# Recurrent channels of a hybrid block relaid by heads, gate products on 64-row halves of the array

## The chip, the cores and the metric

The kernel runs on all 8 cores of one Trainium2 chip, each core with its own two sequences of the batch. A time is the device time of the slowest core, in microseconds (us). The profile shown is of core 1, the slowest of that execution. PE is TensorE, DVE is VectorE, ACT is ScalarE, POOL is GpSimd, SP is SyncE.

## What is computed

```python
h = rmsnorm(x, g_norm) * (1 + scale) + shift
z = h @ w_in                      # B, C, V, G of mixer A; rg_v, rg_g; m_a, m_b
u = causal_conv3(sc_c * sc_v)
y_a = (sc_b * u * silu(sc_g)) @ sc_w_out
v = causal_conv4(rg_v)            # 1280 channels = 16 heads x 80
vh = v.reshape(bn, s, 16, 80)
r = sigmoid(einsum('bshd,hde->bshe', vh, w_a) + b_a)
i = sigmoid(einsum('bshd,hde->bshe', vh, w_x) + b_x)
a = exp(-8 * r * softplus(-lam))
state_t = a_t * state_{t-1} + sqrt(1 - a_t**2) * (i * v)_t
y_b = (state * silu(rg_g)) @ rg_w_out
merged = sigmoid(m_a + b0) * y_a + sigmoid(m_b + b1) * y_b
out = rmsnorm(x + gate * (merged @ w_out), g_final)
```

x is 16 x 2048 x 1024 in float32. The gates r and i are block-diagonal: each of the 16 heads multiplies its 80 channels by an 80 x 80 matrix, once for r and once for i.

## The kernel before

A core walks 8 tiles of 512 positions (four tiles to a sequence). Channels lie on the 128 partitions and positions along the free axis, so the recurrence is one scan along a row. All products are bf16 with 512 columns, summed in PSUM. Seven banks are handed out in strict turn: a group of matmuls gets the next bank, and waits until the group seven places before it has been read out.

The order of TensorE's work is written by hand as strings of items. A and B are products of mixer A, R a block of 128 recurrent channels (`rv`, and its gate branch `rg`), G the head gates of such a block (`br` for r, `bi` for i), Z the merge gates, Y the two output projections (`ya` of 8 matmuls, `yb` of 10), O the last projection. From tile 2 on each tile has a mixed stage (`MIXR`: R and G of this tile with Z and Y of the one before) and a stage without gates (`MIXA`). The other engines do not follow a string. `Plan.run_clock` walks the items with 0.2155 us to a matmul, and each small operation is sorted at the end time of its item plus an entry of the table `LAG`; each engine then runs its list strictly in order.

With 128 channels to a block and 80 to a head, heads straddle blocks. `gate_pieces` therefore gives each gate of a block two matmuls over all 128 rows: one on the block itself (L752), and one on the neighbour's channels (L760), whose operand is a neighbour's `vb`, or `cmb`, a tile that DVE puts together from the halves of both neighbours (L1112). So G is four matmuls for two banks. Around it, for each block:

- ACT copies `rv` into `rbuf` and starts the convolution in `vbuf` (`rb`, `vi`), DVE adds three taps (`c2`, `c1`, `c0`, L1096), and ACT rounds the result to bf16 (`vb`, L923), which G reads;
- ACT takes tanh of the two banks (`tr` L931 and `ti` L937) and two exponentials (`ea`, `e2`); after each second block `rt` (L957) does two square roots, with a load of the function table before and after;
- DVE does `tim`, `tiw`, the scan and `prg`, which `yb` reads a tile later.

In the first two tiles the weights come as float32 from HBM and are rounded on the way, by DMAs that POOL issues (`wada`, `wall`, `wm`, L1257, and `wg`, L1242); later tiles read bf16 copies (`wsc`).

## Time and profile before

| | us |
|---|---|
| two timed runs | 1478.73 and 1715.63 (median 1597.18) |
| profiled execution | 1476.17 |
| its span on core 1, first to last instruction | 1474.3 |
| spans of the 8 cores | 1458.0 to 1474.3 |
| granted clock of the cores | 0.991 to 0.994 |
| PE, DVE, ACT, POOL busy | 1398.5, 1012.5, 872.6, 265.9 |

The profiled execution has 1.9 us outside its span and lies 2.6 us under the lower of the two timed runs. The matmul rows give 379 ns as the length of one matmul, though in a stream one starts each 216 ns: the records overlap, and a busy sum of PE counts covered time once.

### The profile page before, as it was taken

What the parts mean: (1) busy time and instruction counts of PE and PEld (TensorE: products, weight loads), DVE (VectorE), ACT (ScalarE), POOL (GpSimd) and SP (SyncE); (2) the same over time, 40 slices, a digit from 0 to 9 for tenths busy, and PEclk for the clock granted to TensorE, in tenths of its full rate; (3) what the DMA queues carried; (4) which work ended last, traced back from release to release, by engine and by line L of the source; (5) the groups of instructions that cost most, each with busy time, mean ns of one, the idle gap of its engine ahead of it and who ended that gap; (6) DMA issues with size and microseconds to landing.
All of it is one profiled execution on the core that took longest, in us unless ns stands there. A gap on an engine that the chain in (4) does not pass through costs nothing.

```text
span 1474.3 us, 23806 instructions; the slowest of 8 cores (1458.0 to 1474.3 us)
## 1 busy us (share of the span) xinstructions
PE 1398.5 (95%) x6624; PEld 636.6 (43%) x6624; DVE 1012.5 (69%) x1535; ACT 872.6 (59%) x1313; POOL 265.9 (18%) x552
## 2 busy tenths in 40 slices
PE   0899999889999999999999999999999999999996
PEld 0444444334444444444444444444444444444442
DVE  3366886668687666787577875878667875777514
ACT  3337887665687347864588446874488645873211
POOL 2111012221223011220112101220012211220013
PEclk9999999899999999999999999999999999999998
DMA  9999777798999963468433863358533774435511
GB/s 199 187 175 183 209 155 141 127 227 233 249 199 240 294 229 119 147 171 278 155 124 144 245 201 129 127 173 257 177 134 131 204 257 148 146 121 175 204 61 71
DMA packets 64720, 263.50 MB, mean 179 GB/s; under 512 B 21712, under 2 KB 21840, under 8 KB 45264
## 3 DMA queue, kind: packets, MB, share of 16 engines
q1 hardware_dynamic: 52608, 215.59, 43.4%
q0 software_dynamic: 11408, 44.30, 19.7%
q10 hardware_dynamic: 576, 2.10, 0.5%
q8 instruction: 56, 0.92, 0.2%
q14 instruction: 72, 0.59, 0.2%
HBM read 262.76 MB, written 39.32 MB: 205 GB/s over the span
## 4 chain that ended last, share of the span: by engine, by line
PE 85%; DMA 5%; issue 3%; ACT 3%; DVE 2%; POOL 1%; SPq 0%; DVEq 0%; another core or an unknown queue 0%; POOLq 0%; ACTq 0%
PE bank L674 58%; PE bank L782 9%; PE bank L774 7%; PE bank L818 6%; PE bank L760 2%; PE bank L752 2%; DMA sgb_s<-x 2%; DMA ring_s<-wm 1%; DMA ring_s<-wsc 1%; PE bank L728 1%; DMA xb_s<-x 1%; PE pst L711 0%; PE bank L808 0%; ACT sgb_s L840 0%; DVE vbuf_s L1096 0%
## 5 line engine op out<-in xcount | busy, mean ns | idle before, releaser
L674 PE MATMUL bank<-hT_s,ring_s 128*128 128x512 bf16 x4096 | 905.6, 380 | 10.3 <-DMA ring_s<-wm 7.7
L674 PEld LDWEIGHTS bank<-hT_s,ring_s 128*128 128x128 bf16 x4096 | 400.6, 98 | 496.1 <-issue 17.5
L1096 DVE SCALAR_TENSOR_TENSOR vbuf_s<-rbuf_s,cst_s,vbuf_s 128x512 f32<-128x512 f32 x240 | 179.8, 749 | 117.1 <-ACT vbuf_s L906 82.8
L782 PE MATMUL bank<-prg_s,ring_s 128*128 128x512 bf16 x640 | 148.6, 379 | 1.3 <-DVE prg_s L1149 1.3
L1314 POOL TENSOR_TENSOR merged_s<-ubuf_s,gbuf_s 128x512 bf16<-128x512 f32 x64 | 88.7, 1386 | 191.9 <-DVE gbuf_s L1160 191.8
L818 PE MATMUL bank<-wout_s,merged_s 128*128 128x512 bf16 x484 | 109.2, 379 | 1.3 <-POOL merged_s L1314 1.3
L864 ACT ACTIVATE pbuf_s<-bank 128x512 f32<-128x512 f32 x64 | 38.1, 596 | 115.3 <-PE bank L674 110.1
L774 PE MATMUL bank<-pa_s,ring_s 128*128 128x512 bf16 x448 | 105.8, 379 | 0.0
L1136 DVE TENSOR_TENSOR_SCAN trb_s<-ab_s,hst_s,tib_s 128x512 f32<-128x512 f32 x80 | 102.5, 1281 | 4.8 <-DVE hst_s L1130 0.2
L875 ACT ACTIVATE ubuf_s<-pbuf_s,prm_s 128x512 f32<-128x512 f32 x64 | 51.8, 809 | 83.1 <-DVE pbuf_s L1052 83.1
L782 PEld LDWEIGHTS bank<-prg_s,ring_s 128*128 128x128 bf16 x640 | 62.6, 98 | 77.0 <-issue 1.7
L893 ACT ACTIVATE rbuf_s<-bank 128x512 f32<-128x512 f32 x80 | 47.5, 594 | 81.5 <-PE bank L674 81.5
L1117 DVE SCALAR_TENSOR_TENSOR tib_s<-tib_s,vbuf_s 128x512 f32<-128x512 f32 x80 | 56.5, 706 | 52.9 <-ACT tib_s L937 52.7
L970 ACT ACTIVATE ubuf_s<-bank,prm_s 128x512 f32<-128x512 f32 x64 | 43.9, 686 | 71.0 <-PE bank L674 60.8
L1282 POOL COPY haloA_s<-pbuf_s 128x2 f32<-128x2 f32 x64 | 21.3, 333 | 346.0 <-DVE pbuf_s L1052 346.0
L923 ACT ACTIVATE vb_s<-vbuf_s 128x512 bf16<-128x512 f32 x80 | 50.1, 626 | 42.3 <-DVE vbuf_s L1096 41.5
L987 ACT ACTIVATE xb_s<-vbuf_s 128x1024 bf16<-128x1024 f32 x28 | 29.6, 1057 | 73.2 <-DVE vbuf_s L1198 58.6
L818 PEld LDWEIGHTS bank<-wout_s,merged_s 128*128 128x128 bf16 x484 | 47.1, 98 | 57.9 <-issue 1.8
L1306 POOL COPY hst_s<-trb_s 128x1 f32<-128x1 f32 x80 | 20.8, 260 | 284.3 <-DVE trb_s L1136 284.2
L1124 DVE TENSOR_TENSOR tib_s<-tib_s,trb_s 128x512 f32<-128x512 f32 x80 | 56.7, 709 | 20.8 <-ACT trb_s L957 20.8
L970 ACT ACTIVATE gbuf_s<-bank,prm_s 128x512 f32<-128x512 f32 x64 | 43.9, 686 | 41.9 <-PE bank L674 41.9
L1052 DVE TENSOR_TENSOR pbuf_s<-bank,pbuf_s 128x512 f32<-128x512 f32 x64 | 43.8, 684 | 34.5 <-PE bank L674 31.9
(138 smaller groups left out, 1754.4 us busy)
## 6 DMA issues: line engine op xcount, KB each, us to landing
ring_s<-wsc SPq DMA_DIRECT2D x82, 1024.0 KB, 7.0
ring_s<-wsc SPq DMA_DIRECT2D x48, 1088.0 KB, 5.2
xb_s<-x SPq DMA_DIRECT2D x59, 512.0 KB, 6.5
ring_s<-wm POOLq DMA_DIRECT2D x16, 1088.0 KB, 14.3
...
```

The costliest lines, as they stand in the source:

```text
L674: ins = e.matmul(bk(key)[:, :], lhsT=w[:, o:o + 128], rhs=hT[i % 2][:, kc, :], start=(kc == 0), stop=(kc == 7))
L774: ins = e.matmul(bk(key)[:, :], lhsT=w[:, o:o + 128], rhs=pa_of(i)[:, kc, :], start=(kc == 0), stop=(kc == 7))
L782: ins = e.matmul(bk(key)[:, :], lhsT=w[:, o:o + 128], rhs=prg[:, i % 2, kc, :], start=(kc == 0), stop=(kc == NRC - 1))
L818: ins = e.matmul(bk(key)[:, :], lhsT=merged[:, kc, s * 128:(s + 1) * 128], rhs=wout[:, kc, hh * 512:(hh + 1) * 512], start=(kc == 0), stop ...
L875: e.activation(out=ubuf[n % 2][:], in_=pbuf[n % 2][:, 2:2 + TT], func=AF.Identity, scale=prm[:, Q_SCW + 3 * j + 2:Q_SCW + 3 * j + 3], bias ...
L923: e.activation(out=vb[n % 4][:], in_=vbuf[:, n % 4, :], func=AF.Copy).then_inc(made["vb"], 1)
L970: e.activation(out=(ubuf if a else gbuf)[j % 2][:], in_=bk(key)[:, :], func=AF.Tanh, scale=0.5, bias=prm[:, q0:q0 + 1]).then_inc(evac_of(k ...
L1096: e.scalar_tensor_tensor(out=vbuf[:, n % 4, :], in0=rbuf[n % 2][:, t:t + TT], scalar=cst[:, C_RGW + 4 * j + t:C_RGW + 4 * j + t + 1], in1= ...
L1117: e.scalar_tensor_tensor(out=tib[n % NG][:], in0=tib[n % NG][:], scalar=1.0, in1=vbuf[:, n % 4, :], op0=ALU.add, op1=ALU.mult).then_inc(ma ...
L1124: e.tensor_tensor(out=tib[n % NG][:], in0=tib[n % NG][:], in1=trb[n % NG][:], op=ALU.mult).then_inc(made["tiw"], 1)
L1136: e.tensor_tensor_scan(out=trb[n % NG][:], data0=ab[n % NG][:], data1=tib[n % NG][:], initial=hst[:, j:j + 1], op0=ALU.mult, op1=ALU.add). ...
L1314: e.tensor_tensor(out=merged[:, j, :], in0=ubuf[j % 2][:], in1=gbuf[j % 2][:], op=ALU.add).then_inc(made["mg"], 1)
```

## The change

The 1280 recurrent channels are put in another order, in the columns of `w_in`, the rows of `rg_w_out` and all per-channel constants (`rg_channels`). Each half of 8 heads has five blocks. Blocks 1 to 4 hold the first 64 channels of two heads, one head on partitions 0 to 63 and one on 64 to 127. Block 0 holds the tails, 16 channels of each of the 8 heads, four heads on each half of the partitions.

A gate product then needs only rows of one half. Each matmul of G contracts 64 rows, and they come in pairs: rows 0 to 63 into bank `bx`, rows 64 to 127 into bank `by`. A pair uses two 64-row halves of the array. A block of heads takes two pairs, the tail block five: 13 pairs for each five blocks, in place of 20 matmuls. The weights put r and i of a head on the two halves of its bank, crosswise: `bx` has r of the lower head at 0 to 63 and its i at 64 to 127, `by` the reverse.

What goes with it:

- `tr` and `ti` become two ACT instructions of 64 partitions each, since their inputs lie in two banks.
- `cmb` is gone; `vb` moves from ACT to DVE (L1108 of the new file), with 7 buffers in place of 4, since the tail block is read by all five gate products of its half. `vbuf` gets 5 buffers.
- The items R carry other pairs of groups (`R_GROUPS`), the tail block first, and its gates last (`G_ORDER`).
- The clock counts 2.6 matmuls for a G in place of 4 (`WIDE`), and `LAG` has other numbers.
- `wg` is 128 x 3328 in place of 128 x 5120.

```diff
-WIDE = {"ya": 8, "yb": 10, "br": 2, "bi": 2}
+WIDE = {"ya": 8, "yb": 10, "bx": 1.3, "by": 1.3}
...
+R_GROUPS = [(n, HALF * h + r) for h in range(2) for n, r in (("rv", 0), ("rv", 1), ("rg", 1), ("rv", 2), ("rg", 2), ("rv", 3), ("rg", 3),
+                                                            ("rv", 4), ("rg", 4), ("rg", 0))]
+G_ORDER = [HALF * h + r for h in range(2) for r in (1, 2, 3, 4, 0)]
...
-                near = NEAR[j]
-                e.wait_ge(made["vb"], max(10 * i + max(near + [j]) + 1, n + 1) if len(near) == 1 else n + 1)
-                for g, name in enumerate(("br", "bi")):
-                    key = (name, i, j)
-                    emptied(e, key)
-                    e.matmul(bk(key)[:, :], lhsT=wg[:, g, 2 * j, :], rhs=vb[n % 4][:], start=True, stop=False)
...
-                for g, name in enumerate(("br", "bi")):
-                    key = (name, i, j)
-                    e.matmul(bk(key)[:, :], lhsT=wg[:, g, 2 * j + 1, :], rhs=other[:], start=False, stop=True).then_inc(full_of(key), 1)
+                e.wait_ge(made["vb"], 10 * i + (b if r else HALF * h + 4) + 1)
+                w0, first = 13 * h, HALF * h
+                if r:
+                    terms = [(w0 + r - 1, vb_of(i, b)), (w0 + 4 + r - 1, vb_of(i, first))]
+                else:
+                    terms = [(w0 + 9 + p, vb_of(i, first + 1 + p)) for p in range(4)] + [(w0 + 8, vb_of(i, first))]
+                kx, ky = ("bx", i, g), ("by", i, g)
+                emptied(e, kx)
+                emptied(e, ky)
+                for m, (w, v) in enumerate(terms):
+                    on, off = m == 0, m == len(terms) - 1
+                    ins_x = e.matmul(bk(kx)[:, :], lhsT=wg[0:64, w, :], rhs=v[0:64, :], start=on, stop=off)
+                    ins_y = e.matmul(bk(ky)[:, :], lhsT=wg[64:128, w, :], rhs=v[64:128, :], start=on, stop=off)
+                ins_x.then_inc(full_of(kx), 1)
+                ins_y.then_inc(full_of(ky), 1)
...
-                e.activation(out=trb[n % NG][:], in_=bk(("br", i, j))[:, :], func=AF.Tanh, scale=0.5,
-                             bias=prm[:, Q_RBA + j:Q_RBA + j + 1]).then_inc(evac_of(("br", i, j)), 1)
+                e.activation(out=trb[n % NG][0:64, :], in_=bk(("bx", i, g))[0:64, :], func=AF.Tanh, scale=0.5,
+                             bias=prm[0:64, Q_RBA + b:Q_RBA + b + 1])
+                e.activation(out=trb[n % NG][64:128, :], in_=bk(("by", i, g))[64:128, :], func=AF.Tanh, scale=0.5,
+                             bias=prm[64:128, Q_RBA + b:Q_RBA + b + 1]).then_inc(made["tr"], 1)
```

On PE, the ninth and tenth gate products of tile 3 near the end of its mixed stage, before. L752 and L760 are the gates, L774 `ya`, L782 `yb`, L674 a product of `hT`.

```order
L752 MATMUL bank5<-vb2_s,wg_s 128x512
L752 MATMUL bank6<-vb2_s,wg_s 128x512
L760 MATMUL bank5<-cmb2_s,wg_s 128x512
L760 MATMUL bank6<-cmb2_s,wg_s 128x512
L674 MATMUL bank0<-hT0_s,ring3_s 128x512 x8
L674 MATMUL bank1<-hT0_s,ring3_s 128x512 x8
L752 MATMUL bank2<-vb3_s,wg_s 128x512
L752 MATMUL bank3<-vb3_s,wg_s 128x512
L760 MATMUL bank2<-vb2_s,wg_s 128x512
L760 MATMUL bank3<-vb2_s,wg_s 128x512
L774 MATMUL bank4<-pa_s,ring3_s 128x512 x8
L782 MATMUL bank5<-prg_s,ring3_s 128x512 x10
```

The same engine after, from one pair into the tenth product (the tail block's) to the same `yb`. L764 works on rows 0 to 63, L765 on rows 64 to 127.

```order
L765 MATMUL bank3<-vb2_s,wg_s 128x512
L764 MATMUL bank2<-vb3_s,wg_s 128x512
L765 MATMUL bank3<-vb3_s,wg_s 128x512
L764 MATMUL bank2<-vb4_s,wg_s 128x512
L765 MATMUL bank3<-vb4_s,wg_s 128x512
L764 MATMUL bank2<-vb0_s,wg_s 128x512
L765 MATMUL bank3<-vb0_s,wg_s 128x512
L781 MATMUL bank4<-pa_s,ring3_s 128x512 x8
L789 MATMUL bank5<-prg_s,ring3_s 128x512 x10
```

The banks fall as before, two to a gate product; the ninth product still fills banks 5 and 6, and `yb` still takes bank 5 seven groups later. What stands on either side of a gate product is a full-height matmul.

On ACT at the same place, before: `tr` and `ti` of the eighth gate product (banks 1 and 2), then `ea`, `e2`, the two square roots, and `tr`, `ti` of the ninth (banks 5 and 6).

```order
L840 ACTIVATE sgb_s,stat_s<-xb2_s 128x1024
L840 ACTIVATE sgb_s,stat_s<-xb0_s 128x1024
L931 ACTIVATE trb1_s<-bank1,prm_s 128x512
L937 ACTIVATE tib1_s<-bank2,prm_s 128x512
L945 ACTIVATE ab1_s<-trb1_s,prm_s 128x512
L950 ACTIVATE trb1_s<-trb1_s,prm_s 128x512
L957 ACTIVATE trb0_s<-trb0_s,prm_s 128x512
L957 ACTIVATE trb1_s<-trb1_s,prm_s 128x512
L931 ACTIVATE trb2_s<-bank5,prm_s 128x512
L937 ACTIVATE tib2_s<-bank6,prm_s 128x512
```

And after (L932 and L934 are the halves of `tr`, L939 and L941 those of `ti`, L961 the square roots):

```order
L932 ACTIVATE trb1_s<-bank1,prm_s 64x512
L934 ACTIVATE trb1_s<-bank2,prm_s 64x512
L939 ACTIVATE tib1_s<-bank1,prm_s 64x512
L941 ACTIVATE tib1_s<-bank2,prm_s 64x512
L949 ACTIVATE ab1_s<-trb1_s,prm_s 128x512
L954 ACTIVATE trb1_s<-trb1_s,prm_s 128x512
L932 ACTIVATE trb2_s<-bank5,prm_s 64x512
L934 ACTIVATE trb2_s<-bank6,prm_s 64x512
L961 ACTIVATE trb0_s<-trb0_s,prm_s 128x512
L961 ACTIVATE trb1_s<-trb1_s,prm_s 128x512
L939 ACTIVATE tib2_s<-bank5,prm_s 64x512
L941 ACTIVATE tib2_s<-bank6,prm_s 64x512
```

The last read of bank 5 was the first instruction behind the square roots; it is still the first behind them, but two halves of `tr` now stand ahead of the roots.

## Rows read from the trace of the kernel before

**Rows 1.** Page, parts 1 and 4: the span, the engines' busy time, the chain by engine.

```profile
span 1474.3 us, 23806 instructions; the slowest of 8 cores (1458.0 to 1474.3 us)
...
PE 1398.5 (95%) x6624; PEld 636.6 (43%) x6624; DVE 1012.5 (69%) x1535; ACT 872.6 (59%) x1313; POOL 265.9 (18%) x552
...
PE 85%; DMA 5%; issue 3%; ACT 3%; DVE 2%; POOL 1%; SPq 0%; DVEq 0%; another core or an unknown queue 0%; POOLq 0%; ACTq 0%
```

**Rows 2.** Busy time by stretch; last columns granted clock, DMA share, GB/s.

```profile
0.00:100.00 100.00, 57.00 (x390) 29.48 (x391) 43.43 (x112) 34.14 (x54) 19.41 (x47) 0.98 0.98 186
100.00:362.00 262.00, 244.72 (x1133) 109.28 (x1132) 194.99 (x288) 179.36 (x266) 50.07 (x110) 0.97 0.85 184
362.00:1388.00 1026.00, 1024.72 (x4772) 465.38 (x4771) 748.03 (x1099) 643.33 (x968) 176.28 (x378) 1.00 0.59 185
```

**Rows 3.** Waits of PE: what for, us in total, times, longest.

```profile
PE bank L688 <- DMA ring_s<-wada: 24.2, 2, 23.3
PE pst L711 <- DVE sgb_s L1026: 13.7, 1, 13.7
PE bank L674 <- DMA ring_s<-wm: 7.7, 2, 7.3
```

**Rows 4.** Timeline of PE, tile 3, the end of its mixed stage.

```profile
620.76 0.59 PE L752 MATMUL bank<-vb_s,wg_s 128*128 128x512 bf16 x2
621.19 0.59 PE L760 MATMUL bank<-cmb_s,wg_s 128*128 128x512 bf16 x2
621.62 1.89 PE L774 MATMUL bank<-pa_s,ring_s 128*128 128x512 bf16 x8
...
625.50 0.59 PE L752 MATMUL bank<-vb_s,wg_s 128*128 128x512 bf16 x2
...
632.41 0.38 PE L782 MATMUL bank<-prg_s,ring_s 128*128 128x512 bf16 x1
```

**Rows 5.** Groups of instructions: busy, mean ns of one, idle before.

```profile
L1149 DVE TENSOR_TENSOR prg_s<-trb_s,sgb_s 128x512 bf16<-128x512 f32 x80 | 54.9, 686 | 5.4 <-DVE trb_s L1136 5.4
...
L931 ACT ACTIVATE trb_s<-bank,prm_s 128x512 f32<-128x512 f32 x80 | 54.5, 682 | 3.5 <-PE bank L760 0.9 <-DVE prg_s L1149 0.9
...
L923 ACT ACTIVATE vb_s<-vbuf_s 128x512 bf16<-128x512 f32 x80 | 50.1, 626 | 42.3 <-DVE vbuf_s L1096 41.5
...
L752 PE MATMUL bank<-vb_s,wg_s 128*128 128x512 bf16 x160 | 47.6, 379 | 0.0
...
L1112 DVE COPY cmb_s<-vb_s 64x512 bf16<-64x512 bf16 x96 | 41.4, 431 | 37.7 <-ACT vb_s L923 36.3
...
L760 PE MATMUL bank<-cmb_s,wg_s 128*128 128x512 bf16 x96 | 28.6, 379 | 1.3 <-DVE cmb_s L1112 1.3
...
L760 PE MATMUL bank<-vb_s,wg_s 128*128 128x512 bf16 x64 | 19.0, 379 | 0.0
```

**Rows 6.** Weight loads of PE (PEld) and matmuls around a stop in tile 1.

```profile
268.34 0.14 PEld L674 LDWEIGHTS bank<-hT_s,ring_s 128*128 128x128 bf16 x2 [7.74 <-issue]
```

```profile
268.37 0.58 PE L674 MATMUL bank<-hT_s,ring_s 128*128 128x512 bf16 x1 [7.27 <-DMA ring_s<-wm]
```

**Rows 7.** Timeline of PE where transposes stand between matmuls.

```profile
336.02 0.61 PE L711 MATMUL pst<-ident_s,sgb_s 128*128 128x128 bf16 x8
336.47 0.81 PE L674 MATMUL bank<-hT_s,ring_s 128*128 128x512 bf16 x3
```

**Rows 8.** Busy time of the mixed stage of tile 3, columns as in rows 2.

```profile
532.90:634.80 101.90, 101.90 (x474) 46.19 (x473) 69.64 (x103) 75.07 (x112) 18.66 (x35) 1.00 0.40 142
```

**Rows 9.** Timeline of ACT, the same end of the mixed stage.

```profile
624.26 0.67 ACT L931 ACTIVATE trb_s<-bank,prm_s 128x512 f32<-128x512 f32 x1
624.83 0.68 ACT L937 ACTIVATE tib_s<-bank,prm_s 128x512 f32<-128x512 f32 x1
...
628.28 1.33 ACT L957 ACTIVATE trb_s<-trb_s,prm_s 128x512 f32<-128x512 f32 x2
...
630.93 0.69 ACT L931 ACTIVATE trb_s<-bank,prm_s 128x512 f32<-128x512 f32 x1
```

More of the change, by code:

```diff
@@ L34, with heads_of, rg_channels @@
 P_A0, P_R0, P_M0, NPIECE = 0, 8, 13, 21
+HALF = NRC // 2
+R_GROUPS = [(n, HALF * h + r) for h in range(2) for n, r in (("rv", 0), ("rv", 1), ("rg", 1), ("rv", 2), ("rg", 2), ("rv", 3), ("rg", 3),
+                                                            ("rv", 4), ("rg", 4), ("rg", 0))]
+G_ORDER = [HALF * h + r for h in range(2) for r in (1, 2, 3, 4, 0)]
+G_AT = {b: g for g, b in enumerate(G_ORDER)}
+NGP = 2 * (2 * 4 + 5)
+def heads_of(h, p):
+    return 8 * h + 2 * p, 8 * h + 2 * p + 1
+def rg_channels(b):
+    h, r = divmod(b, HALF)
+    if r:
+        return np.concatenate([np.arange(HD * hd, HD * hd + 64) for hd in heads_of(h, r - 1)])
+    return np.concatenate([np.arange(HD * heads_of(h, p)[side] + 64, HD * heads_of(h, p)[side] + HD) for side in range(2) for p in range(4)])
 def piece_columns():
@@ L460, in build_nc, with v_slot, v_before, v_of @@
             hta[it[1:]] = acc
-    cmb_val, acc = {}, 0
-    for i_ in range(NT):
-        for j_ in range(NRC):
-            for jj_ in (j_ + 1, j_ - 1):
-                if jj_ in CMB_SLOT:
-                    acc += 1
-                    cmb_val[(i_, jj_)] = acc
-    cmb_prev = {}
-    order_ = sorted(CMB_SLOT)
-    for i_ in range(NT):
-        for n_, jj_ in enumerate(order_):
-            if n_ >= 3:
-                cmb_prev[(i_, jj_)] = (i_, order_[n_ - 3])
-            elif i_:
-                cmb_prev[(i_, jj_)] = (i_ - 1, order_[n_ + 3])
+    def v_slot(i, b):
+        return (2 * i + b // HALF + b % HALF) % NV
+    def v_before(i, b):
+        n = 10 * i + b - (9 if b % HALF == 4 else 4)
+        return 10 * (n // 10) + G_AT[n % 10] if n >= 0 else None
+    def v_of(i, b):
+        return vbuf[:, v_slot(i, b), :]
+    def vb_of(i, b):
+        return vb[(10 * i + b) % NVB]
+    def gates_done(e, n):
+        i, b = divmod(n, 10)
+        filled(e, ("by", i, HALF * (b // HALF) + 4))
     def tail_at(i, j):
@@ L603, in agenda @@
                 elif engine == "sp" and it[1] == 0:
-                    put(end[("bi", 0, 7)] + 12.0, "row")
+                    put(end[("by", 0, 7)] + 12.0, "row")
                 elif engine == "sp":
@@ L621, in agenda @@
                     if i:
-                        put(max(free_at, end[("bi", 0, 7)] + 12.0 if i == 2 else 0.0), "xP", i, s)
+                        put(max(free_at, end[("by", 0, 7)] + 12.0 if i == 2 else 0.0), "xP", i, s)
                     done[k] = (at[it] if i else 40.0) + 3.4
@@ L746, in pe_program @@
+                if (i, g) == (0, 0):
                     e.wait_ge(wg_in, 16)
-                near = NEAR[j]
-                e.wait_ge(made["vb"], max(10 * i + max(near + [j]) + 1, n + 1) if len(near) == 1 else n + 1)
-                for g, name in enumerate(("br", "bi")):
-                    key = (name, i, j)
-                    emptied(e, key)
-                    e.matmul(bk(key)[:, :], lhsT=wg[:, g, 2 * j, :], rhs=vb[n % 4][:], start=True, stop=False)
-                if len(near) == 1:
-                    other = vb[(10 * i + near[0]) % 4]
-                else:
-                    other = cmb[CMB_SLOT[j]]
-                    e.wait_ge(made["cmb"], cmb_val[(i, j)])
@@ L1103, in dve_program @@
                                        op1=ALU.mult).then_inc(evac_of(("rg", i, j)), 1)
[L1104 to L1112 removed]
             elif op == "tim":
[L1114 to L1117 removed]
+                i, g = args
+                n, b = 10 * i + g, G_ORDER[g]
+                drained(e, ("by", i, g))
+                e.scalar_tensor_tensor(out=tib[n % NG][:], in0=tib[n % NG][:], scalar=1.0, in1=v_of(i, b), op0=ALU.add,
                                        op1=ALU.mult).then_inc(made["tim"], 1)
@@ L1144, in dve_program @@
                     slot_done(e, lent_last[5])
[L1145 to L1146 removed]
+                b = G_ORDER[j]
+                if i == 2 and b in (2, 6):
+                    e.wait_ge(out_p[b // 4], 16)
                 e.wait_ge(made["scan"], n + 1)
[L1148 to L1149 removed]
+                drained(e, ("rg", i, b))
+                e.tensor_tensor(out=prg[:, i % 2, b, :], in0=trb[n % NG][:], in1=sgb[:, n % NSG, :], op=ALU.mult).then_inc(made["prg"], 1)
             elif op == "ya":
@@ L1425, in _host_layout @@
     w_in = np.asarray(inp["w_in"][0], f)
-    cols = np.concatenate([np.arange(c, c + 128) for pc in piece_columns() for c in pc])
+    cols = np.concatenate([c for pc in piece_columns() for c in pc])
+    chan = np.stack([rg_channels(b) for b in range(NRC)])
     wall = _pieces(w_in[:, cols])
```

214 lines of the change are left out of this document (95 added, 119 removed).

## The prediction

> **What bounds the kernel now.** I read the page's busy shares first, then the chain, then stretches, then the waits of the engine that came out on top. PE is busy 1398.5 of 1474.3 us, and it carries 85% of the chain that ended last [rows 1]. The stretches say where the rest is [rows 2]. In the first 100 us PE is busy 57.0; from 100 to 362 us, the rest of tiles 0 and 1, it lacks 17.3 of 262; from 362 to 1388 us it lacks 1.3 of 1026. Its waits are all early: 24.2 us for the conditioning weights, 13.7 for the first normalised rows, 7.7 for `wm` [rows 3]. So over six of eight tiles the time is the number of matmuls times their step, and nothing else. The step comes from the timeline: from 620.76 to 632.41 us stand 54 matmuls of 512 columns (4, 8, 10, 4, 16, 4 and 8), 11.65 us, or 0.2157 us each [rows 4]. The 379 ns of a matmul row is its latency; in a stream 163 ns of that lies beside the next. Whatever takes a step from PE in those tiles gains its full 0.2157 us, provided that no other engine becomes late.
>
> **PE, streaming.** The gate products were 320 matmuls (160, 96 and 64) [rows 5], 320 x 0.2157 = 69.0 us. The changed kernel issues 26 pairs in a tile, 208 pairs in all, 416 matmuls on half the rows. If the two of a pair run side by side, a pair costs one step: 44.9 us, a gain of 24.2. (A block of heads goes from 0.86 to 0.43 us, a tail block from 0.86 to 1.08.) If they run one behind the other it is 89.7 us, a loss of 20.7. No row of before shows a matmul on half the array, so both ends stay; I take side by side, since the two touch neither a common row of the array nor a common bank.
>
> The Trainium skill, "TensorE: Matmul & The Clock Gate", Part 3, reports concurrent matmuls for row tiles, with 3.07 times the speed for four tiles of 32 rows; that is the end I take, but it is no row here.
>
> **PE, going from full height to halves and back.** Each gate product stands between full-height matmuls; only the last two of tile 0 are neighbours. That makes 79 islands and 158 changes. The trace has no such change. The lower bound is nothing: transposes between matmuls start and end without a gap, eight in 0.45 us [rows 7]. The upper bound is a full stop: the next matmul waits until the one before has ended, 379 - 216 = 163 ns, and then for its first weights, which at a real stop begin 30 ns ahead of their matmul [rows 6]. That is 0.193 us a change, 30.5 us in all. Neither row is near the thing itself (the transposes keep all 128 rows, the stop had 7.3 us of idle ahead of it), so I take the middle: 0.097 us, 15.3 us in all. It is the largest uncertain term, and it lies bare on the path, since PE has no idle time to hide it. A gate product of heads then costs 0.43 + 0.19 = 0.62 us against 0.86, a tail block 1.27.
>
> The Trainium skill, "TensorEngine Tiling (Array Packing)", Key Properties, says that changing the tiling mode, not just the tile, drains the TensorE. It speaks against this change, and taken at its word it makes the term 30.5 in place of 15.3 us; that is my third case below.
>
> **The early tiles.** Fifteen of the 80 gate products stand before 268 us, where PE then waits 7.3 us for a `wm` transfer [rows 6]. What PE gains ahead of that may only lengthen the wait: at most 15 x 0.302 = 4.5 us is lost there. But the slot that the transfer fills is given free by PE itself, and the gate weights are 1.7 in place of 2.6 MB on a DMA that is 98% busy up to 100 us [rows 2]. So between 0 and 4.5 us; I take 1.
>
> **ACT.** `tr` and `ti` become four instructions. I price a half at a whole one, since a row's length goes with its 512 columns. Successive ones start 0.57 us apart [rows 9], so each G costs 1.14 us more. `vb` leaves ACT, 0.63 us a block [rows 5]. In the mixed stage ACT goes from 75.1 us [rows 8] by +11.4 and -6.3 to about 80 of about 100: 80% full, not the bound. Beside PE it costs nothing, except where a bank is wanted at once. That place is the ninth gate product. It fills bank 5, and `yb` wants bank 5 seven groups later, at 632.41 [rows 4]. Before, its last reader starts at 630.93 [rows 9] and is done 0.8 us ahead. Now that reader, a half of `ti`, is behind four more instructions (two more for the eighth product, the two halves of its own `tr`), 2.3 us, less the 0.6 of a `vb`; and `yb` itself comes some 0.3 us earlier. It would be 1.2 us late. Against it, the two long squares just ahead are now sorted before one merge gate, where ACT had idle time, and that alone could take the 1.2 back. So 0 to 1.2 us in each of tiles 2 to 7, 0 to 7 us; I take 2.
>
> **DVE and the rest.** DVE loses 96 half copies at 431 ns, 41.4 us, and gets 80 roundings of 128x512 float32 to bf16. The nearest rows are that copy and the product that writes bf16 from float32, 686 ns [rows 5]: 34 to 55 us, so -7 to +14 us on an engine that is busy 69.6 of 101.9 us in the mixed stage [rows 8]. Off the path: 0. The only one waiting is G for `vb`, and it stands more than 80 matmuls, over 17 us, behind the `rv` that it needs in the mixed stage (64, or 13.8 us, in tile 0). The wait of G for `cmb`, 1.3 us in all [rows 5], goes, and I count it as nothing since it lies ahead of the `wm` stop. The new buffers are enough: each is written again long after the gate product that read it.
>
> **The sum.** -24.2 + 15.3 + 1 + 2 = -5.9 us, against the profiled execution's own 1476.2: **1470 us**. With each term at its best end it is 1452, at its worst 1494. The two timed runs shown are 1478.7 and 1715.6, and their median of 1597.2 describes neither; my figure is for an execution like the lower one and the profiled one. A measurement of this kernel can tell about 2% from no change, 29.5 us: below 1446.7 is faster, above 1505.7 slower. Even the whole streaming gain, 24.2 us or 1.6%, stays inside that.
>
> **Rivals.**
>
> *Changes cost next to nothing.* If weights of a half can be loaded under the full-height matmul ahead as now, only 3 us remain of the 15: 1476.2 - 24.2 + 3 + 3 = 1458, from 1452 to 1462. For it: the transposes [rows 7].
>
> *Each change is a full stop.* 1476.2 - 24.2 + 30.5 + 1 + 2 = 1485.5, 1480 to 1496: the gain is eaten where it is made. For it: the 163 ns of latency that a stream hides are there in every matmul row, and a change must at least have nothing left in the rows it takes.
>
> *The halves do not overlap*, so the change does not do what it says. The place is the second matmul of each pair; the price is 0.2157 us for each of 208 pairs if fully serial. With x the extra time of a pair, the kernel is slower than before from x = 5.9 / 208 = 28 ns on, and by over 2% from (29.5 + 5.9) / 208 = 170 ns. Fully serial with the middle price of changes: 1476.2 + 20.7 + 15.3 + 3 = 1515, 1500 to 1530. Against it: weights are no limit, as their load is 98 ns under a step of 216, and two would still fit.
>
> *ACT is late in the whole mixed stage*, not at one bank. At 80% full with order fixed, each gate product could hold its banks 1 us too long, and the group seven places on would wait; 60 products of tiles 2 to 7 at 0.5 us give 30 us, 1500. Against it: ACT waits for PE again and again, which is room.
>
> **How the numbers follow.** The forecast's own case (1462 to 1480) has 0.50, cheap changes 0.18, full stops 0.17, no overlap 0.10, ACT late 0.05. The range is to hold 8 in 10: from 1455, into the cheap case, to 1498, past all of the full-stop case and short of the serial one. Faster by over 2% is ruled out by the size of the gain except for something I do not see: 0.02. Slower by over 2% is nearly all of the serial case and some of the late ACT: 0.11. The rest, 0.87, is within 2%.
>
> **What the profile after would show.** Right: two gate matmuls starting within some tens of ns of each other, and the next pair 0.216 us later. From the first gate matmul of a head block to the next full-height one some 0.6 us, with the surplus as a gap at either end. The mixed stage at about 100.8 us in place of 101.9 (40 steps, 8.63 us, become 26 steps and 20 changes, 5.61 + 1.94), and the stage without gates unchanged at 69.0. ACT's 320 halves near 0.68 us each. Bank 5 at `yb` waited for by up to 1.2 us. Wrong: if pairs start 0.2 us apart, the serial case; if gaps before or behind the gates are under 0.03 or near 0.19 us, the cheap or the full-stop case; if PE waits for ACT at many banks, the last.

## The result and the profile after

The changed kernel took 1488.4 us (median of 11 runs, from 1486.25), the kernel before 1479.9 on the same chip (10 runs, from 1477.74). The ratio is **1.0058, 95% interval 1.0047 to 1.0069**: slower by 0.6%, where 0.4% faster was forecast. By the 2% that I allowed the measurement it is no difference, but the interval leaves out 1, and 1488 is 18 us off my 1470: inside my range of 1455 to 1498, on the wrong side of the kernel before. The profiled run took 1489.6 us, its slowest core 1487.8. A few runs, of either kernel, had one half of the chip disturbed; the ratios here leave them out.

Page of the changed kernel, parts 1 and 4, against [rows 1]:

```profile
span 1487.8 us, 23738 instructions; the slowest of 8 cores (1469.6 to 1487.8 us)
...
PE 1388.8 (93%) x6589; PEld 613.2 (41%) x6720; DVE 1033.9 (69%) x1519; ACT 940.5 (63%) x1393; POOL 282.5 (19%) x552
...
PE 80%; DMA 9%; ACT 4%; issue 4%; DVE 2%; POOL 1%; DVEq 0%; ACTq 0%; POOLq 0%; SPq 0%
```

PE's records lack 131 of its 6720 matmuls on this core, so the 10 us less of busy time mean little: on the six cores with complete records it is 1392 to 1400 us, against 1394 to 1399 before. ACT is busy 68 us more, DVE 21. Busy time by stretch, against [rows 2]:

```profile
0.00:100.00 100.00, 55.28 (x375) 28.95 (x381) 42.58 (x110) 32.59 (x52) 23.07 (x49) 0.95 0.99 191
100.00:362.00 262.00, 233.62 (x1079) 99.32 (x1099) 191.26 (x275) 191.79 (x279) 51.25 (x106) 0.97 0.78 173
362.00:1388.00 1026.00, 1013.23 (x4746) 445.84 (x4841) 763.25 (x1083) 696.26 (x1031) 186.12 (x377) 1.00 0.60 184
```

From 100 to 362 us PE now lacks 28.4 us, 11 more than before (10 more in the mean of the eight cores). The waits of PE, against [rows 3]:

```profile
PE bank L679 <- DMA ring_s<-wm: 8.7, 3, 7.1
PE bank L825 <- POOL merged_s L1317: 5.0, 1, 5.0
PE bank L789 <- DVE prg_s L1152: 4.9, 1, 4.9
...
PE bank L679 <- DMA ring_s<-wsc: 2.7, 1, 2.7
PE bank L789 <- ACT tib_s L939: 2.7, 5, 0.6
...
PE bank L764 <- DVE vb_s L1108: 2.0, 1, 2.0
PE bank L679 <- DVE sgb_s L1113: 2.0, 1, 2.0
```

Since the cores differ by up to 18 us I took marks that all eight have, the first matmul of a tile's first and of its last gate product, from each core's timeline of PE, and the mean of the eight cores. In tile 0 the last two gate products stand together, and the mark is the start of the ninth. "0 to 1" is the way from the last gate of tile 0 to the first of tile 1. The rows from e7 on belong to experiments below (us; the end is the mean span):

```
                      start gates0 0 to 1 gates1 1 to 2 gates2 2 to 3 tile3  end
before                115.6   82.1   24.4   85.9   65.0   76.1   98.6 170.9 1468.1
after                 116.0   80.8   33.0   86.0   69.8   74.9  102.4 170.8 1480.4
e7  whole tanh        115.7   78.3   30.2   86.7   67.1   75.3  101.4 170.0 1469.4
e13 whole, old delays 114.9   80.3   27.6   86.4   68.6   75.0  100.9 170.0 1470.1
e16 new order alone   115.0   81.7   27.9   87.4   64.5   76.5  100.0 170.9 1473.6
e1  old delays        113.9   85.0   32.5   85.7   71.5   74.8  103.4 175.0 1505.2
```

The mean end is 12.3 us later. The ways 0 to 1, 1 to 2 and 2 to 3 lost 8.6, 4.8 and 3.8 us, 17.2 together; the gates of the same tiles gained 2.4. A steady tile, where I had forecast -1.1, gained 0.1, and from tile 3 to the end it is 2.9 in all. So tile 3 starts 15.2 us later.

### The profile page after: what moved, and what is told of

Its sections match the earlier page's. It is cut to its first block, busy times and chain, and to the rows that moved or that the text cites. A ratio compares the mean times of both kernels' runs of the same rounds, so it can differ in the third digit from the quotient of the medians.

```text
span 1487.8 us, 23738 instructions; the slowest of 8 cores (1469.6 to 1487.8 us)
## 1 busy us (share of the span) xinstructions
PE 1388.8 (93%) x6589; PEld 613.2 (41%) x6720; DVE 1033.9 (69%) x1519; ACT 940.5 (63%) x1393; POOL 282.5 (19%) x552
## 4 chain that ended last, share of the span: by engine, by line
PE 80%; DMA 9%; ACT 4%; issue 4%; DVE 2%; POOL 1%; DVEq 0%; ACTq 0%; POOLq 0%; SPq 0%
PE bank L679 56%; PE bank L789 8%; PE bank L825 6%; PE bank L781 6%; DMA ring_s<-wada 3%; DMA ring_s<-wm 3%; PE bank L764 3%; DMA xb_s<-x 2%; DMA ring_s<-wsc 1%; ACT trb_s L934 1%; ACT L961 0%; ACT trb_s L961 0%; PE bank L815 0%; ACT ab_s L949 0%; ACT L939 0%
## 5 line engine op out<-in xcount | busy, mean ns | idle before, releaser
L1100 DVE SCALAR_TENSOR_TENSOR vbuf_s<-rbuf_s,cst_s,vbuf_s 128x512 f32<-128x512 f32 x240 | 184.5, 777 | 52.5 <-ACT vbuf_s L913 41.1
L1317 POOL TENSOR_TENSOR merged_s<-ubuf_s,gbuf_s 128x512 bf16<-128x512 f32 x64 | 94.4, 1476 | 184.3 <-DVE gbuf_s L1163 184.1
L825 PE MATMUL bank<-wout_s,merged_s 128*128 128x512 bf16 x482 | 112.2, 386 | 5.8 <-POOL merged_s L1317 5.0
L1113 DVE SCALAR_TENSOR_TENSOR sgb_s<-sgb_s,bank 128x512 f32<-128x512 f32 x80 | 54.0, 681 | 67.8 <-ACT sgb_s L923 67.5
L923 ACT ACTIVATE sgb_s<-bank 128x512 f32<-128x512 f32 x80 | 47.4, 594 | 50.0 <-PE bank L679 49.4
L974 ACT ACTIVATE ubuf_s<-bank,prm_s 128x512 f32<-128x512 f32 x64 | 44.1, 689 | 54.8 <-PE bank L679 50.8
L1157 DVE SCALAR_TENSOR_TENSOR ubuf_s<-ubuf_s,bank 128x512 f32<-128x512 f32 x64 | 43.7, 683 | 45.6 <-PE bank L781 45.2
L1119 DVE SCALAR_TENSOR_TENSOR tib_s<-tib_s,vbuf_s 128x512 f32<-128x512 f32 x80 | 68.5, 856 | 5.4 <-ACT tib_s L941 5.4
```

What stands on the lines that cost most here:

```text
L825: ins = e.matmul(bk(key)[:, :], lhsT=merged[:, kc, s * 128:(s + 1) * 128], rhs=wout[:, kc, hh * 512:(hh + 1) * 512], start=(kc == 0), stop ...
L1100: e.scalar_tensor_tensor(out=v_of(i, j), in0=rbuf[n % 2][:, t:t + TT], scalar=cst[:, C_RGW + 4 * j + t:C_RGW + 4 * j + t + 1], in1=v_of(i, ...
L1113: e.scalar_tensor_tensor(out=sgb[:, n % NSG, :], in0=sgb[:, n % NSG, :], scalar=1.0, in1=bk(("rg", i, j))[:, :], op0=ALU.add, op1=ALU.mult ...
L1119: e.scalar_tensor_tensor(out=tib[n % NG][:], in0=tib[n % NG][:], scalar=1.0, in1=v_of(i, b), op0=ALU.add, op1=ALU.mult).then_inc(made["tim ...
L1317: e.tensor_tensor(out=merged[:, j, :], in0=ubuf[j % 2][:], in1=gbuf[j % 2][:], op=ALU.add).then_inc(made["mg"], 1)
```

## What PE does with halves

Timeline of PE of the changed kernel, tile 3, against [rows 4]; columns: start, duration, engine, line, operation, count:

```profile
638.53 2.32 PE L789 MATMUL bank<-prg_s,ring_s 128*128 128x512 bf16 x10
640.79 0.39 PE L764 MATMUL bank<-vb_s,wg_s 64*128 64x512 bf16 x1
640.79 0.39 PE L765 MATMUL bank<-vb_s,wg_s 64*128 64x512 bf16 x1
641.01 0.38 PE L764 MATMUL bank<-vb_s,wg_s 64*128 64x512 bf16 x1
641.02 0.38 PE L765 MATMUL bank<-vb_s,wg_s 64*128 64x512 bf16 x1
641.32 3.63 PE L679 MATMUL bank<-hT_s,ring_s 128*128 128x512 bf16 x16
```

The two matmuls of a pair start within 10 ns, the next pair 0.22 us later, and the full-height one 0.31 us after the second pair. The last full-height one before (the tenth of the row at 638.53) starts 9 x 0.216 = 1.94 us on, at 640.47, so the pair comes 0.32 us behind it. A change thus costs 0.31 or 0.32 less a step of 0.216: 0.10 us, either way. Two kernels put this on a longer ruler.

**e4: each gate product issues its first pair twice more.** The repeated results are overwritten; the output stays that of the change.

```
+ w, v = terms[0]
+ e.matmul(bk(kx)[:, :], lhsT=wg[0:64, w, :], rhs=v[0:64, :], start=True, stop=True)
+ e.matmul(bk(ky)[:, :], lhsT=wg[64:128, w, :], rhs=v[64:128, :], start=True, stop=True)
+ (the same two once more)
```

> The changed kernel; each gate product issues its first pair three times (the sums are started anew, so the result is the same). 160 more pairs, no more changes between full height and halves. If the halves of a pair run side by side as the trace of the change shows (starts 0 to 10 ns apart, next pair 0.215 us later), the steady tile grows by 20 x 0.2157 = 4.3 us less what hides in the 0.6 us wait of yb: 170.8 becomes 174.5 to 175.1.

One run: 1511.4 us. From the first gate of a steady tile to its last (nine more gate products) it takes 78.5 in place of 74.6 us: 18 pairs more, 18 x 0.2157 = 3.88 us. A pair costs one step, and no more. (A steady tile took 174.4 us, 0.1 under what I had expected.)

**e5: as e4, with one full-height matmul between the two repeated pairs.**

```
+ e.matmul(bk(kx)[:, :], lhsT=wg[:, w, :], rhs=v[:, :], start=True, stop=True)
```

> As the run with two more pairs, with one full-height matmul between them (its sum is thrown away): one matmul and two more changes per gate product. The trace of the change shows 0.105 us extra on either side of a gate product. If that is the price of a change between tile shapes, wherever it is, the steady tile is 10 x (0.2157 + 2 x 0.105) = 4.3 us longer than with two more pairs, about 179. If the 0.105 us comes from something else at the edge of a gate product (semaphore waits, bank checks), the additional matmul costs only 2.2 us a tile.

One run: 1539.3 us. Its timeline of PE:

```profile
925.59 0.39 PE L763 MATMUL bank<-vb_s,wg_s 64*128 64x512 bf16 x1
925.60 0.39 PE L764 MATMUL bank<-vb_s,wg_s 64*128 64x512 bf16 x1
925.91 0.39 PE L765 MATMUL bank<-vb_s,wg_s 128*128 128x512 bf16 x1
926.24 0.39 PE L766 MATMUL bank<-vb_s,wg_s 64*128 64x512 bf16 x1
926.24 0.39 PE L767 MATMUL bank<-vb_s,wg_s 64*128 64x512 bf16 x1
926.46 0.38 PE L770 MATMUL bank<-vb_s,wg_s 64*128 64x512 bf16 x1
```

The gates of a tile go from 78.5 to 82.4 us: nine times one step and two changes, so a change costs (3.9 / 9 - 0.216) / 2 = 0.11 us. The first two terms of my sum, -24.2 and +15.3 us, hold. The loss is on the other engines.

## What ACT does with halves

Timeline of ACT of the changed kernel, tile 0, against [rows 9]:

```profile
201.82 0.81 ACT L882 ACTIVATE ubuf_s<-pbuf_s,prm_s 128x512 f32<-128x512 f32 x1
202.52 0.67 ACT L932 ACTIVATE trb_s<-bank,prm_s 64x512 f32<-64x512 f32 x1
203.21 0.68 ACT L934 ACTIVATE trb_s<-bank,prm_s 64x512 f32<-64x512 f32 x1
203.91 0.68 ACT L939 ACTIVATE tib_s<-bank,prm_s 64x512 f32<-64x512 f32 x1
204.62 0.68 ACT L941 ACTIVATE tib_s<-bank,prm_s 64x512 f32<-64x512 f32 x1
205.97 0.68 ACT L932 ACTIVATE trb_s<-bank,prm_s 64x512 f32<-64x512 f32 x1 [0.66 <-DVE prg_s L1152]
```

A half lasts 0.68 us, as forecast. But the next instruction starts 0.69 to 0.71 us after it, and behind whole tanh ones 0.57 [rows 9]: the 0.1 us by which those overlap is gone. Four halves hold ACT for 2.81 us where two whole ones held it for 1.14, so a gate product costs 1.67 us more and not 1.14. Who waits then is seen on DVE and PE in the same stretch. DVE:

```profile
205.73 0.68 DVE L1126 TENSOR_TENSOR tib_s<-tib_s,trb_s 128x512 f32<-128x512 f32 x1
210.22 1.61 DVE L1100 SCALAR_TENSOR_TENSOR vbuf_s<-rbuf_s,cst_s,vbuf_s 128x512 f32<-128x512 f32 x2 [3.81 <-ACT vbuf_s L913]
...
226.98 0.69 DVE L1152 TENSOR_TENSOR prg_s<-trb_s,sgb_s 128x512 bf16<-128x512 f32 x1 [0.17 <-DVE trb_s L1138]
```

PE:

```profile
219.56 1.89 PE L679 MATMUL bank<-hT_s,ring_s 128*128 128x512 bf16 x8 [1.96 <-DVE sgb_s L1113]
221.29 1.89 PE L781 MATMUL bank<-pa_s,ring_s 128*128 128x512 bf16 x8
228.07 3.85 PE L789 MATMUL bank<-prg_s,ring_s 128*128 128x512 bf16 x10 [4.89 <-DVE prg_s L1152]
```

Eight halves stand ahead of the copy `vi` (L913) in ACT's order, so the taps (L1100) find nothing to do for 3.8 us. The last `prg` of the tile comes at 226.98, and PE stands still for 4.9 us. In the kernel before PE waits 1.3 us there (row at 221.49 under e16). The halves do not make this stop: e7 below is without them and has it too. The stop costs twice: the ten matmuls behind it take 3.85 us, where the same ten took 2.32, since the granted clock is at the lower of its two levels there (last row below, 0.50; the columns are those of [rows 2]):

```profile
219.00:223.00 4.00, 3.44 (x16) 1.49 (x16) 3.48 (x5) 2.78 (x6) 0.38 (x2) 1.00 0.81 274
...
228.00:230.00 2.00, 1.93 (x5) 0.72 (x6) 1.90 (x4) 0.00 (x0) 0.05 (x1) 0.50 0.03 8
```

**e7: the change with whole tanh instructions.** `tr` reads all of bank `bx` and `ti` all of `by`, so each block's gates come from mixed heads; everything else as the change.

```
- (tr: two 64-partition activations, from bx and by; ti: likewise)
+ e.activation(out=trb[n % NG][:], in_=bk(("bx", i, g))[:, :], func=AF.Tanh, ...)
+ e.activation(out=tib[n % NG][:], in_=bk(("by", i, g))[:, :], func=AF.Tanh, ...)
```

> The changed kernel with tr and ti as one instruction each again, on the whole of bx and of by: r and i are mixed between heads, so the gates are wrong, but each engine's work is that of the change less 160 ACT instructions. Theory H (halves on ACT): the 1.67 us that they cost a gate product (0.70 against 0.57 us start to start, four against two) are what makes the first tiles late and holds bank 5; without them PE's wait at yb goes and the tile falls to about 170.2, and 8 to 15 us come back against the change: ratio to before 0.992 to 0.998. Theory D (the new table or the rounding on DVE, since the old kernel with the new table also took 32.8 us from tile 0 to tile 1): within 3 us of the change, ratio 1.003 to 1.006.

1477.7 us, ratio 1.0014 (0.9991 to 1.0038): the halves cost 1.0058 - 1.0014, 0.4% (with both intervals 0.2 to 0.7%). By the mean span in the table above they cost 11.0 us, 0.7%: 8.0 ahead of tile 3 and 3.0 behind. The ratio lies between the two theories' ranges (0.992 to 0.998, 1.003 to 1.006). A steady tile takes 170.0 us, 0.9 less than before, close to the 1.1 that the PE terms give. All of the wait for bank 5 is gone too. DVE and PE of e7 in tile 0:

```profile
205.24 1.61 DVE L1096 SCALAR_TENSOR_TENSOR vbuf_s<-rbuf_s,cst_s,vbuf_s 128x512 f32<-128x512 f32 x2 [2.14 <-ACT vbuf_s L913]
...
222.94 4.42 PE L789 MATMUL bank<-prg_s,ring_s 128*128 128x512 bf16 x10 [4.75 <-DVE prg_s L1148]
```

The taps find nothing to do for 2.1 us in place of 3.8, and the other waits of PE on DVE from 0 to 1 fall from 3.0 to 0.3 us in the mean of the eight cores. That is where the halves lose their 2.8 us. But the wait for the last `prg` is as long as in the change. It is shorter in the kernels with whole tanh and the delays of before: 0.9 and 0.6 us in e7b and e13 below.

**e3: the kernel before with `tr` and `ti` as halves.** The same edit the other way: each whole activation becomes one on partitions 0 to 63 and one on 64 to 127.

> The kernel before, in which tr and ti are two instructions of 64 partitions each, on the same banks and with the old table; PE and DVE do what they did. In the change a half starts 0.70 us after the one before, where whole ones start 0.57 apart, so four halves cost 2.8 us in place of 1.15: 1.65 us a gate product, not the 1.14 of the prediction. Theory H: PE waits for banks or prg, 4 to 12 us, most in the first three tiles; ratio 1.003 to 1.008. Theory T: below 2 us, ratio 0.999 to 1.001, steady tile 170.9 us.

1561.0 us, ratio 1.0558 (1.0488 to 1.0629). Waits of PE:

```profile
PE bank L674 <- DVE sgb_s L1106: 21.4, 21, 1.9
PE bank L782 <- ACT trb_s L933: 14.4, 6, 2.9
```

So in the old order of the side engines this edit alone loses 5.6%, far above the 0.3 to 0.8% that I had expected. The change was not cheap on ACT; its table of delays had made room for it.

## Which of the other parts costs

**e1: the change with the table of delays (`LAG`) of before.**

> The changed kernel with the LAG table of before (each entry it uses). Trace of the change: the steady tile is 170.8 us as before (170.9), and the 12 us by which the mean core span grew lie between 199 and 554 us: +8.6 from tile 0's last gates to tile 1's first, +4.8 from tile 1's last to tile 2's first, +3.8 from tile 2 to 3. Theory T (the new table orders DVE and ACT badly in the first tiles): those three shrink to within 2 us of before, ratio to before 0.995 to 1.000. Theory H (more work, whatever the order: 160 more ACT instructions, and the bf16 rounding on DVE): they stay, ratio 1.003 to 1.010, and the steady tiles may get worse too.

1521.5 us, ratio 1.0288 (1.0241 to 1.0334). The steady tile goes from 170.8 to 175.0 us; PE waits 12.7 us for the bank that `gbuf` frees and 9.3 for `tib`. Neither theory had room for so much. **e2: the kernel before with the new table** (`vb` and `cmb` left at 6.0 and 6.7).

> The kernel before with the LAG table of the changed one (vb and cmb, which are on other engines there, keep their old entries). Theory T: the first tiles lose as in the change, 5 to 15 us, ratio 1.004 to 1.010, with PE's wait for prg at tile 0's first yb at 4 to 6 us in place of 1.3. Theory H: within 3 us of before, ratio 0.998 to 1.002.

1496.5 us, ratio 1.0141 (1.0115 to 1.0166), 32.8 us from 0 to 1 against 24.4. This is above both ranges too. So the table looked like a repair: with halves it gives back 2.3%, and where there are none it costs. That reading was still too simple.

**e7b: whole tanh and the old table** closes the square.

> The changed kernel with one whole tanh instruction for a block's r half and one for its i half (so the halves of a block's gates come from the wrong head), and with the delays (LAG) of before; everything else as the change. It closes a square: new table with halves 1.006, old table with halves 1.029, new table with whole instructions 1.001. Theory A (the delays were retuned only to make room for the half instructions on ACT, and cost time by themselves, as in the kernel before, where they gave 1.014): without the halves the old delays are the better ones again; from the first gate of a tile to the next in tiles 3 to 7 it stays at 170.0 us, from the last gate of tile 0 to the first of tile 1 some 25 us (24.4 before, 30.2 with the new delays), ratio 0.994 to 0.998. Rival B (the new order of the recurrent blocks itself needs the new delays): over 1.005, with that stretch at 30 us or more.

Its two usable runs took 1474.5 and 1478.6 us, against 1476.0 for the kernel before; no interval. 0 to 1 takes 27.5 us (e7 30.2), the start of tile 0 to its last gate 1.9 more than e7, and the mean end is 1468.6 against 1469.4. Without the halves, and with the new gate products and order, the two tables come out even; why the new one costs 1.4% in e2 and nothing here is not shown. My theory A wanted 25 us there, the rival 30; neither is met: some 3 us of it is neither halves nor table.

**e6: the change with the rounding `vb` back on ACT.**

```
- e.tensor_copy(out=vb_of(i, j)[:], in_=v_of(i, j)).then_inc(made["vb"], 1)     (DVE)
+ e.activation(out=vb_of(i, j)[:], in_=v_of(i, j), func=AF.Copy).then_inc(...)  (ACT)
```

> The changed kernel with vb back on ACT at the same table entry. If the rounding on DVE is what makes it late in the first tiles, 3 to 8 us come back against the change (ratio to before 1.000 to 1.003). If DVE is not the cause, ACT only gets 80 more instructions of 0.63 us: same as the change or slower, ratio 1.006 to 1.015, with longer waits for banks in the steady tile (170.8 us becomes 171.5 or more).

1484.6 us, ratio 1.0064 (1.0045 to 1.0084), the same as the change. Perhaps this was so only because ACT bound; hence **e13: whole tanh, old table, `vb` on ACT**, ACT's load of before, with DVE spared the copies of `cmb` (12 a tile of 0.43 us [rows 5], where my expectation says nine of 0.29).

> The changed kernel with whole tanh instructions (gates taken from mixed heads) and the delays of before, and the rounding of v to bf16 back on ACT. ACT then has the instructions of before, DVE 9 copies of 0.29 us a tile less than before, PE 14 pass steps a tile less. The profiled run with the rounding on DVE had a mean span of 1468.6 us, against 1468.1 before, with 27.5 us from the last gate of tile 0 to the first of tile 1 (before 24.4), 68.4 (65.0) from tile 1 to 2 and 100.8 (98.6) from 2 to 3. Theory A (the 10 roundings a tile of 0.42 us on DVE, 22 of 24.5 us busy there, are what is left of the loss): the first stretch falls to 24 to 25.5 us, the three together by 5 us or more, ratio 0.993 to 0.997. Rival B (the new order of the recurrent blocks and of the tiles' tails is what is left): the three stretches stay within 2 us of 196.7 us in all, ratio 0.998 to 1.002.

1476.4 us, ratio 1.0009 (0.9997 to 1.0021), 27.6 us from 0 to 1: rival B. In these two pairs it makes no difference beyond some 0.2% where the rounding is done (e14 below is another case).

**e16: the kernel before, with only the order of the recurrent columns changed**, two value blocks (v) first and the branch gates (g) one item later, as in the change.

```
- v0 g0 | v1 g1 | v2 g2 | v3 g3 | v4 g4
+ v0 v1 | g0 v2 | g1 v3 | g2 v4 | g3 g4
```

The change has v0 v1 | g1 v2 | g2 v3 | g3 v4 | g4 g0, since its tail block comes last.

> The kernel before with nothing changed but the order in which the recurrent columns are computed: in each half v0 v1 | g0 v2 | g1 v3 | g2 v4 | g3 g4 (v the values, g the branch's gate), two to a product item, as the change has it, instead of v0 g0 | v1 g1 | v2 g2 ... Gates, engines and delays are those of before. Theory A (this bunching is what the change loses in its first tiles without half instructions: two value blocks at once give ACT and DVE six taps and two copies behind one item, and PE then waits for the bank of a g block): the way from the last gate of tile 0 to the first of tile 1 grows from 24.4 to about 27.5 us, the same from tile 1 to 2 from 65.0 to about 68, 2 to 3 from 98.6 to 100 or more, steady tiles within 0.5 us of 170.9; ratio 1.004 to 1.008. Rival B (it is not the order of the columns but the gate products themselves, a tail block that needs all five value blocks of its half): ratio 0.998 to 1.002 and the first of these stretches at 25 us or less.

1482.2 us, **ratio 1.0033 (1.0014 to 1.0053)**. Timeline of PE of e16, and behind it that of the kernel before:

```profile
204.78 10.52 PE L682 MATMUL bank<-hT_s,ring_s 128*128 128x512 bf16 x47
215.74 1.89 PE L682 MATMUL bank<-hT_s,ring_s 128*128 128x512 bf16 x8 [0.43 <-DVE sgb_s L1110]
217.46 1.89 PE L782 MATMUL bank<-pa_s,ring_s 128*128 128x512 bf16 x8
222.32 3.58 PE L790 MATMUL bank<-prg_s,ring_s 128*128 128x512 bf16 x10 [2.97 <-DVE prg_s L1157]
```

```profile
204.75 13.76 PE L674 MATMUL bank<-hT_s,ring_s 128*128 128x512 bf16 x61
218.35 1.89 PE L774 MATMUL bank<-pa_s,ring_s 128*128 128x512 bf16 x8
221.49 2.32 PE L782 MATMUL bank<-prg_s,ring_s 128*128 128x512 bf16 x10 [1.25 <-DVE prg_s L1149]
```

The order alone costs 3.5 of the 8.6 us from 0 to 1, as theory A wanted, by the same wait for the last `prg` and the same slow ten matmuls behind it (3.58 us), 1.5 among the gates of tile 1 and 1.4 us from 2 to 3. It costs nothing from 1 to 2 (64.5), where I had expected 3, and nothing in steady tiles. The ratio is just under the 1.004 to 1.008 that I expected.

## In search of a faster kernel

**e9: quarter tiles.** Each pair is issued as four 64x64 matmuls; the r parts of a block then lie in one bank and `tr` is one whole instruction, `ti` two halves. The output is the reference's.

```
+ ins_x = e.matmul(bk(kx)[0:64, :], lhsT=wg[0:64, w, 0:64], rhs=v[0:64, :], ...)
+ ins_x = e.matmul(bk(kx)[64:128, :], lhsT=wg[64:128, w, 64:128], rhs=v[64:128, :], ...)
+ ins_y = e.matmul(bk(ky)[64:128, :], lhsT=wg[0:64, w, 64:128], rhs=v[0:64, :], ...)
+ ins_y = e.matmul(bk(ky)[0:64, :], lhsT=wg[64:128, w, 0:64], rhs=v[64:128, :], ...)
```

> The changed kernel with each pair as four matmuls on 64 rows and 64 columns: the two r parts into one bank, the two i parts into the other, so tr is one whole instruction and only ti is two. If four quarters run side by side in one step, PE is as in the change, ACT saves 80 halves and 0.84 us a gate product: ratio to before 0.996 to 1.002, below the change. If quarters overlap only two by two (two pairs of steps), the gates cost 44.9 us more, ratio 1.03 to 1.04. If weights of 64 columns load late under the new shape, in between.

1482.3 us, ratio 1.0042 (1.0028 to 1.0056): better than the change, but not within the 0.996 to 1.002 that I expected. Timeline of PE:

```profile
742.63 1.46 PE L791 MATMUL bank<-prg_s,ring_s 128*128 128x512 bf16 x6
744.02 0.40 PE L764 MATMUL bank<-vb_s,wg_s 64*64 64x512 bf16 x1
744.02 0.40 PE L765 MATMUL bank<-vb_s,wg_s 64*64 64x512 bf16 x1
744.02 0.40 PE L766 MATMUL bank<-vb_s,wg_s 64*64 64x512 bf16 x1
744.03 0.40 PE L767 MATMUL bank<-vb_s,wg_s 64*64 64x512 bf16 x1
744.26 0.38 PE L764 MATMUL bank<-vb_s,wg_s 64*64 64x512 bf16 x1
```

Four quarters start together, and the next four 0.24 us later, where pairs take 0.22. A steady tile takes 170.2 us. ACT's row behind a `tr` shows the lost overlap again: whole `tr` at 744.90, the half behind it at 745.62, 0.72 us later.

Four variants of e9 followed. **e10: gate products two and two** (10 stretches of gates in a tile become 6), so that 8 changes a tile go.

> The kernel of quarter tiles (each pair of 64-row matmuls as four 64x64 ones, so that the r parts of a block lie in one bank and tr is one whole instruction; ratio 1.004), with the gate products placed two and two where the order allows (10 stretches of gates in a tile become 6: G0 G1, G2 G3, G3..G4 apart, G5 G6, G8 G9). Theory A (each change between full and half height costs 0.10 us on PE, whatever else): 4 stretches fewer are 8 changes fewer, 0.8 us a tile, the tile-to-tile time goes from 170.2 to 169.4 us, ratio 0.999 to 1.001. Rival B (the second product of two in a row waits for its banks, still being read by ACT): each costs up to 0.6 us, the tile time is 170.5 us or more and the ratio 1.005 or more.

Ratio 1.0076 (1.0058 to 1.0094), the steady tile 172.2 us: rival B. On most cores PE now waits 9.7 us, in 5 times, where `yb` wants a bank that ACT reads late. The 0.8 us a tile that eight changes fewer should save (an estimate from 0.10 each) do not show: bunching the gates made ACT late for more. **e12: tails earlier** (`tim` 4.45 to 1.8, `tail_step` 5.2 to 4.0).

> The kernel of quarter tiles (ratio 1.004) with two of the delays set back to those of before: tim 4.45 to 1.8 and tail_step 5.2 to 4.0, so that DVE is given a tile's scans and the products for the output matmuls some 4 to 5 us earlier in its order. Theory A (the later tails of the new table are why PE waits 4.9 us for the last product of tile 0, and stands at 31.2 us from the last gate of tile 0 to the first of tile 1 where before stood at 24.4): that stretch falls to 25 to 28 us, tile 1 to 2 by 1 to 2 us, the rest stays; ratio 0.998 to 1.001. Rival B (what makes them late is ACT or the taps ahead of them, not the place of the tails): the stretch stays at 30 us or more, ratio 1.003 to 1.010, and waits of PE on DVE appear elsewhere.

Ratio 1.0144 (1.0124 to 1.0164): a miss. 31.6 us from 0 to 1, no gain, and 173.2 in a steady tile; moving these two entries alone does not bring the `prg` earlier (PE still waits 4.7 us for it). The ratio is above both ranges. **e11: the old table**, and **e14: the old table with `vb` on ACT**.

> The kernel of quarter tiles (tr one whole instruction, ti two halves, v rounded on DVE; ratio 1.004 with the new delays) with the delays of before. Theory A (the old delays hurt only where ACT is full, and one half instruction more a gate product, 0.84 us, is about half of what the change added): between 1.004 and 1.029, some 1.008 to 1.018, with PE waits on DVE gbuf at the merged product of L827 of 3 to 9 us. Rival B (quarters have removed enough): 0.998 to 1.004, tile to tile 170.0 to 170.3 us.

> The kernel before's placement of everything but the gates: quarter tiles, the delays of before, v rounded on ACT. Theory A (ACT is what the old delays have no room for; v on ACT adds 0.5 us a gate product to it): slower than the same with v on DVE, by 0.3 to 1.5%. Rival B (DVE is what binds in the first tiles): faster than it by 0.2 to 0.5%.

Ratios 1.0161 (1.0138 to 1.0184) and 1.0308 (1.0286 to 1.0331): theory A in both. With the rounding on ACT it is 1.5% slower than without, so with half instructions and the old table it does matter where the rounding is done. **e15: e9 with `vb` on ACT.**

> The kernel of quarter tiles with the new delays (ratio 1.004) and v rounded on ACT. With whole and half instructions as in the change the move made no difference (1.0064 against 1.0058). Theory A (in the first tiles DVE binds once ACT has room): ratio 0.998 to 1.002. Rival B (neither place matters): 1.003 to 1.006.

Ratio 1.0039 (1.002 to 1.0059), as e9: rival B. None of these beats the kernel before. The best kernels with half-height gates that compute the reference are e9 and e15, still 0.4% slower than it.

## Why the prediction was wrong

- **PE, streaming, -24.2: right.** Pairs overlap wholly; e4 shows 3.9 us for 18 pairs.
- **158 changes at 0.097, +15.3: right.** 0.10 in the timeline, 0.11 by e5. Both ends, cheap and full stop, were open, and I took the middle for want of a nearer row; that it held is luck. The trace differs from the rule "drains the TensorE" (the Trainium skill, "TensorEngine Tiling (Array Packing)", Key Properties), if a drain is the 0.193 us that I made of it: about half of that was paid.
- **ACT at bank 5, +2: right in size.** PE waited 2.7 us in 5 times of about 0.6, and e7 without the halves is 3.0 us shorter from tile 3 to the end.
- **ACT elsewhere, "beside PE it costs nothing": the step that failed.** It was priced from the mixed stage of tile 3, where ACT is 74% busy, and carried to tiles 0 to 2. From 100 to 362 us [rows 2] had PE 17 us short and DVE 195 of 262 us busy. PE's own waits there are 12.3 us for transfers and 1.0 to 1.3 each for `sgb`, `cmb` and `prg` of DVE and `merged` of POOL: chains that were already just in time, and ACT is on them. The price was also low, 1.14 for 1.67 us a gate product, since I took the start-to-start time of whole instructions for halves. e7 gives the term its size: 0.44%, some 6.5 us, by the ratios, and 11.0 us by the mean spans of the profiled runs.
- **The order of the columns: a term that my sum lacked.** e16: +0.33% (0.14 to 0.53), 4.9 us.
- **DVE 0, `vb` moved: right within 0.2% by e6, e13 and e15**, though G did wait for `vb` once, 2.0 us in tile 0 (146.47 us), which I had excluded.
- **The early tiles, +1: right in its own terms.** The waits for `wm` went from 7.7 to 8.7 us (4.9 to 5.7 in the mean of the eight cores). It had only those in it. The gates of tiles 0 to 2 gained 2.4 us, and the ways between them lost 17.2, by the two terms above.

By the ratios it is +0.44% for the halves, +0.33% for the order, and by difference 1.0014 - 1.0033 = -0.19% for the shorter gate products with all that goes with them, where the PE terms alone are -8.9 us, -0.6%. The interval of that difference is wide, 0.3% either way. The traces say where the PE terms went. The table has, as the mean of the eight cores, PE's waits, an estimate of what the lower granted clock costs (the span times one less the mean clock), the span, and the span less both, against before (us):

```
                      waits clock   span  rest
before                 56.7  11.5 1468.1
after                  71.4  18.2 1480.4    -9
e7  whole tanh         63.7  16.1 1469.4   -10
e13 whole, old delays  62.1  16.8 1470.1    -9
e16 new order alone    60.8  12.9 1473.6     0
```

So the 8.9 us of the PE terms are there in all three kernels with half-height gates, and waits and clock take them back. The largest piece that neither halves nor order explain lies from 1 to 2, 67.1 and 68.6 us in e7 and e13 against 65.0 and 64.5 before and in e16. There PE waits for `merged`, which POOL makes, 4.2 and 4.4 us against 3.1 and 2.8, and the granted clock is 0.965 and 0.953 against 0.970 and 0.987. What makes `merged` late stays open: it goes with the gate products themselves or with the tail block, which has to wait for all five value blocks of its half; I did not try that apart.

Of the rivals, "ACT late" named the right engine in the wrong tiles and with the wrong price (30 us in tiles 2 to 7, where 2.7 were seen). The measured 1488 also lies in the band of "each change is a full stop", 1480 to 1496; that is coincidence, since a change costs half of that.
